# Last expert quad with the weights on the stationary side, norm transposes through a diagonal, and a finer first output projection

**Profiler page.** The page is one execution under the profiler, slowest core; times in us unless marked ns, Lnnn a source line. Parts: engine busy times, 40 slices in busy tenths (PEclk is TensorE's granted clock), DMA queues, the critical chain, the costliest instruction groups (busy, mean ns, idle before and its releaser), DMA issues.

```text
span 712.6 us, 13454 instructions
## 1 busy us (share of the span) xinstructions
PE 604.2 (85%) x5881; PEld 434.8 (61%) x5881; DVE 303.0 (43%) x701; ACT 189.8 (27%) x274; POOL 97.2 (14%) x69
## 2 busy tenths in 40 slices
PE   7999998999997696866799989999999788766954
PEld 6999996874554253443398877888655345343531
DVE  3611277572352415720279989766711111010104
ACT  4545365522200000003353123766000000000004
POOL 4786600000000000240000066000000000000000
PEclk9999999999998899989999999999999998989989
DMA  9979464899999999999992752679799999999992
GB/s 280 335 225 397 175 240 175 289 376 424 419 422 420 421 418 419 422 420 414 366 293 90 278 224 65 244 302 383 301 420 421 420 420 420 420 421 420 421 402 103
DMA packets 71384, 240.96 MB, mean 338 GB/s; under 512 B 15612, under 2 KB 40216, under 8 KB 47768
## 3 DMA queue, kind: packets, MB, share of 16 engines
q1 hardware_dynamic: 70312, 238.44, 85.6%
q10 hardware_dynamic: 1008, 1.59, 0.6%
HBM read 238.96 MB, written 1.05 MB: 337 GB/s over the span
## 4 chain that ended last, share of the span: by engine, by line
PE 40%; SPq 25%; DVE 16%; DMA 11%; issue 3%; ACT 3%; POOL 1%; DVEq 0%; POOLq 0%; ACTq 0%
SPq L541 25%; PE pair L2026 9%; PE pair L1851 6%; PE pair L1772 4%; DMA ring<-in_moe_w_up_dram 4%; DMA arena<-in_moe_w_up_dram 4%; DMA ring<-in_moe_w_gate_dram 4%; PE pair L1872 3%; PE pair L1837 3%; PE pair L1883 2%; PE bank L1772 2%; PE pair L1740 2%; DVE XN L1619 1%; PE pair L2188 1%; PE bank L2164 1%
## 5 line engine op out<-in xcount | busy, mean ns | idle before, releaser
L1851 PE MATMUL pair<-ring,arena 128*32 128x256 f32 x1392 | 139.6, 429 | 40.0 <-DMA ring<-in_moe_w_up_dram 17.1
L1851 PEld LDWEIGHTS pair<-ring,arena 128*32 128x32 f32 x1392 | 72.0, 123 | 77.4 <-issue 60.7
L1371 DVE TENSOR_TENSOR arena<-arena,pair 128x256 f32<-128x256 f32 x16 | 6.7, 421 | 234.7 <-PE pair L1851 234.6
L1851 PE MATMUL pair<-arena 128*32 128x256 f32 x304 | 74.5, 462 | 7.4 <-DMA ring<-in_moe_w_up_dram 6.3
L759 ACT ACTIVATE arena<-pair 128x512 f32<-128x512 f32 x16 | 9.6, 597 | 217.6 <-PE pair L1872 217.6
L1872 PE MATMUL pair<-ring,arena 128*32 128x512 f32 x328 | 60.2, 600 | 5.7 <-DVE arena L1376 2.8
L1837 PEld LDWEIGHTS pair<-arena,XN 128*128 128x128 f32 x512 | 58.4, 192 | 6.9 <-issue 5.8
L1837 PE MATMUL pair<-arena,XN 128*128 128x128 f32 x512 | 61.4, 278 | 1.0 <-DVE arena L1345 1.0
L2026 PE MATMUL pair<-hi_parts 128*128 128x256 f32 x208 | 60.1, 289 | 1.2 <-DVE ring_lo L1060 1.2
L644 POOL TENSOR_TENSOR ring_lo<-ring,hi_parts 128x1024 fp32r<-128x1024 f32 x23 | 57.0, 2490 | 26.5 <-ACT hi_parts L826 26.2
L826 ACT ACTIVATE hi_parts<-ring 128x1024 fp32r<-128x1024 f32 x42 | 43.4, 1054 | 27.8 <-PE pair L2026 17.6
(11 more groups left out here) (480 smaller groups left out, 1219.3 us busy)
## 6 DMA issues: line engine op xcount, KB each, us to landing
ring<-in_moe_w_gate_dram SPq DMA_DIRECT2D x48, 1024.0 KB, 22.4
ring<-in_moe_w_up_dram SPq DMA_DIRECT2D x39, 1024.0 KB, 26.0
ring<-in_moe_w_down_dram SPq DMA_DIRECT2D x36, 1024.0 KB, 26.1
ring<-in_ab_w_in_dram SPq DMA_DIRECT2D x14, 1024.0 KB, 11.4
arena<-in_moe_w_down_dram SPq DMA_DIRECT2D x11, 1024.0 KB, 19.0
arena<-in_moe_w_up_dram SPq DMA_DIRECT2D x11, 1024.0 KB, 23.6
ring<-in_cd_w_in_dram SPq DMA_DIRECT2D x10, 1024.0 KB, 12.6
arena<-in_moe_w_gate_dram SPq DMA_DIRECT2D x8, 1024.0 KB, 26.6
```

The costliest lines, as they stand in the source:

```text
L1851: ins = mm((up_ps if k else gate_ps)[cols_of[r], :], XG[:, c, cols_of[r]], w[:, c, :], start=c == 0, stop=c == KC - 1)
```

**Old kernel.**

| what | us |
|---|---|
| median of 3 runs (range) | 712.59 (712.2 to 714.22) |
| time of the profiled execution, and its span | 714.43, 712.6 |
| TensorE busy, VectorE busy, ScalarE busy | 604.2, 303.0, 189.8 |
| mean granted clock of TensorE | 0.948 |
| HBM over the span | 337 GB/s |
| layer 0, last quad: last product of the quad before starts / gate starts / down starts | 324.57 (two products, 1.02 long) / 328.04 / 344.93 |
| layer 1, last quad: gate starts / up starts / down starts | 678.68 / 688.56 / 696.51 |
| VectorE's scaling of 128 x 1024 in a norm (L1011) | 0.75 to 0.81 |
| first squares of the first norm start (L697) | 5.40 |
| layer 0's output projection starts, and its second part after the head transposes | 110.28, 124.11 |

**Task.**

```python
h = h + mixer(rmsnorm(h, norm_mix[layer]))            # layer 0: mLSTM and conv; layer 1: S5 and HGRN2
h = h + hier_moe(rmsnorm(h, norm_ffn[layer]), ...)    # both layers
out = rmsnorm(h, norm_final)

def hier_moe(xf, ...):            # 32 experts, ff = 256, two experts per token inside one group
    combine = ...                 # (tokens, 32), two nonzero weights per token
    for e in range(32):
        hid = silu(xf @ w_gate[e]) * (xf @ w_up[e])       # 1024 -> 256
        y = y + combine[:, e:e + 1] * (hid @ w_down[e])   # 256 -> 1024
```

**Modification.** In the last quad of each layer, `last_gate_or_up` goes expert by expert: it waits for one expert's matrix, takes 128 of its columns (every second one) as the stationary side and the expert's 32 token columns as the moving side, over 8 chunks, and writes the hidden block with ff on the partitions. `last_transposes` puts the two transposes of the combine weights between gate and up, into bank 0. `last_hidden` writes the product of gate and up straight into `HT`; transposes and copy of the hidden block are gone. In norms 0 and 2, VectorE scales the 128 x 128 identity instead of the 128 x 1024 rows, and TensorE multiplies the raw rows by that diagonal instead of transposing. ScalarE starts the first norm after the eighth step of the constants instead of after all of them. Layer 0's output projection begins with two of four conv heads, with the parts made in more and smaller steps and the head transposes one place earlier.

```diff
+        q_last = bank[0][:, 0:T]
...
-            act.wait_ge(consts, 1)
+            act.wait_ge(pool_step, 8)
             norm(0)
...
-                    act.wait_ge(conv_ready, NH)
-                    mix_hi(MT0, MT_hi, NH, 2 * NH)
+                    act.wait_ge(conv_ready, 2)
+                    mix_hi(MT0, MT_hi, NH, NH + 2)
...
-            for q in range(OUT0 + 1, OUT0 + 4):
+            split_hi(OUT0 + 1)
+            act.wait_ge(conv_ready, NH)
+            mix_hi(MT0, MT_hi, NH + 2, 2 * NH)
+            for q in range(OUT0 + 2, OUT0 + 5):
                 split_hi(q)
...
-                    v.tensor_scalar(XN[:, b, :], H[:, b, :], rinv[:, j:j + 1], None, ALU.mult).then_inc(xn_ready, 1)
+                    v.tensor_scalar(XN[:, b, 0:P], ident[:, :], rinv[:, j:j + 1], None, ALU.mult).then_inc(xn_ready, 1)
...
+                def last_hidden(at, wait_up):
+
+                    dve.wait_ge(*main.count("q_psum", at))
+                    for b in range(NB):
+                        v.tensor_copy(Q[:, b, :], q_last[:, b * P:(b + 1) * P]).then_inc(main.of(("ht", "q")[b]), 1)
+                    dve.wait_ge(*main.count("silu", at))
+                    wait_up()
+                    v.tensor_tensor(HT.rearrange("p c t -> p (c t)"), SG, up_ps, ALU.mult).then_inc(main.of("hid"), 1)
...
-            split_lo(OUT0)
-            mix_part(1, MT0, MT_hi, MT0_lo, NH, 2 * NH)
+                if j == 2:
+                    split_lo(OUT0)
+                    mix_part(1, MT0, MT_hi, MT0_lo, NH, NH + 2)
             split_lo(OUT0 + 1)
+            mix_part(2, MT0, MT_hi, MT0_lo, NH + 2, 2 * NH)
             split_lo(OUT0 + 2)
...
             split_lo(OUT0 + 3)
-            mix_part(2, MT0, MT_hi, MT0_lo, 0, NH)
-            for q in range(OUT0 + 4, OUT1):
+            split_lo(OUT0 + 4)
+            mix_part(3, MT0, MT_hi, MT0_lo, 0, NH)
+            for q in range(OUT0 + 5, OUT1):
                 split_lo(q)
...
-                            ins = tp(bank[2 * b + g][:, c * P:(c + 1) * P], xc[:, 4 * g + c, :], ident[:, :])
+                            to = bank[2 * b + g][:, c * P:(c + 1) * P]
+                            if k in (1, 3):
+                                ins = tp(to, xc[:, 4 * g + c, :], ident[:, :])
+                            else:
+                                ins = mm(to, xc[:, 4 * g + c, :], XN[:, b, 0:P], start=True, stop=True)
...
+                        if k == b == 0 and between:
+                            between()
                     if not stop:
                         ins.then_inc(half_used if k == 0 else done[s], 1)
-                    if k == 0 and between:
-                        between()
...
+                def last_gate_or_up(k, at, weights, wait_loaded, finish):
+
+                    for r in range(QE):
+                        wait_loaded(k, r)
+                        w = weights[k][r].rearrange("p (c q f) -> p c f q", c=KC, f=2)
+                        for f in range(2):
+                            for c in range(KC):
+                                if k == r == f == 0 and c % 4 == 0:
+                                    pe.wait_ge(*main.count("xg", at, c // 4))
+                                ins = mm((up_ps if k else gate_ps)[:, f * P + r * CAP:f * P + (r + 1) * CAP],
+                                         w[:, c, f, :], XG[:, c, cols_of[r]], start=c == 0, stop=c == KC - 1)
+                        finish(ins, k, r)
+
+                def last_transposes(at):
+
+                    pe.wait_ge(*main.count("onehot", at, 1))
+                    for b in range(NB):
+                        tp(q_last[:, b * P:(b + 1) * P], SW[:, b], ident[:, :])\
+                            .then_inc(main.of(("ht_psum", "q_psum")[b]), 1)
...
+                    if i == NQ - 1:
+                        last_gate_or_up(0, at, weights, wait_loaded, finish)
+                        last_transposes(at)
+                        last_gate_or_up(1, at, weights, wait_loaded, finish)
+                        last_down(at, weights, wait_loaded, finish)
+                        return
```

More of the change, by code:

```diff
@@ L1391, in moe @@
                     _, _, u_n, u_done = experts_of[layer][i][1][QE - 1]
-                    hidden(main, n0 + i, lambda: dve.wait_ge(u_done, u_n))
-                    if i + 1 < NQ:
+                    if i == NQ - 1:
+                        last_hidden(n0 + i, lambda: dve.wait_ge(u_done, u_n))
+                    else:
+                        hidden(main, n0 + i, lambda: dve.wait_ge(u_done, u_n))
                         gathered(main, n0 + i + 1)
-                    transposed(main, n0 + i)
+                        transposed(main, n0 + i)
                     if layer == 0 and i in preparation:
@@ L1680, in o_wait @@
                 if b == 1:
-                    mix_part(3, MT1, MT1_hi, MT1_lo, 0, NH)
+                    mix_part(4, MT1, MT1_hi, MT1_lo, 0, NH)
                 dve.wait_ge(o_ready, b + 1)
@@ L1693, in _ @@
             split_lo(OUT1 + 3)
-            mix_part(4, MT1, MT1_hi, MT1_lo, NH, 2 * NH)
+            mix_part(5, MT1, MT1_hi, MT1_lo, NH, 2 * NH)
             for q in range(OUT1 + 4, len(split)):
@@ L1720, in norm @@
                         pe.wait_ge(xn_ready, 2 * k + b + 1)
-                    xc = (H if k in (1, 3) else XN)[:, b, :].rearrange("p (q c) -> p c q", c=KC)
+                    xc = H[:, b, :].rearrange("p (q c) -> p c q", c=KC)
                     for g in range(2):
                         for c in range(4):
-                            ins = tp(bank[2 * b + g][:, c * P:(c + 1) * P], xc[:, 4 * g + c, :], ident[:, :])
+                            to = bank[2 * b + g][:, c * P:(c + 1) * P]
+                            if k in (1, 3):
+                                ins = tp(to, xc[:, 4 * g + c, :], ident[:, :])
+                            else:
+                                ins = mm(to, xc[:, 4 * g + c, :], XN[:, b, 0:P], start=True, stop=True)
                         ins.then_inc(xt_psum, 1)
@@ L1904, in signal @@
                         ins.then_inc(main.of("acc_psum") if n else left_acc, 1)
-                    pe.wait_ge(*main.count("ht", at))
+                    pe.wait_ge(*main.count("q", at))
+                    pe.wait_ge(*main.count("hid", at))
                     pe.wait_ge(left_in, 16 * QE * (layer + 1))
                     down_half(0, main, weights, finish)
-                    pe.wait_ge(*main.count("q", at))
                     combine_half(0, main, at, False, True, signal)
@@ L1952, in quad @@
                         pe.wait_ge(bct_ready, {3: 1, 5: 3, 6: 5}[i])
-                    if i + 1 < NQ:
-                        gather(main, at + 1)
+                    gather(main, at + 1)
                     transposes(main, at)
[L1956 to L1961, removed]
+                    pe.wait_ge(*main.count("xg", at + 1, 1))
+                    down(main, at, weights, wait_loaded, finish)
+                    combine(main, at, i == 0, False, lambda ins, b, n: None)
                     if layer == 0:
@@ L2085, in _ @@
             pe.wait_ge(copied0, 12)
-            pe.wait_ge(conv_ready, NH)
-            pe.wait_ge(mix_lo_ready, 1)
             for n, (pair, s, use) in enumerate(outs0):
-                if n == 2:
-                    pe.wait_ge(mix_lo_ready, 2)
+                if n < 3:
+                    pe.wait_ge(mix_lo_ready, n + 1)
                 out_parts(0, pair, s, use, OUT0 + 2 * n, n == 0, n == 3,
@@ L2226, in _ @@
                     s5_in(3)
-            pe.wait_ge(mix_lo_ready, 3)
+            pe.wait_ge(mix_lo_ready, 4)
             for n, (pair, s, use) in enumerate(outs1):
@@ L2232, in _ @@
                 if n == 2:
-                    pe.wait_ge(mix_lo_ready, 4)
+                    pe.wait_ge(mix_lo_ready, 5)
                 out_parts(4, pair, s, use, OUT1 + 2 * n, n == 0, n == 3)
```

**Predicted.** The last quads were taken as bound by the weights' arrival, then by TensorE in a chain. Sum: 712.6 + 9.7 + 10.6 + 1 - 1.3 - 3.2 = 729.4; predicted 729 us, 8 times in 10 between 717 and 750.

**After the run.** The edit cost 11.1% of the run time.

The changed kernel takes 792.31 us (median of 4 runs, 790.55 to 794.83) against 713.4 before: ratio 1.1106, 95% interval 1.1063 to 1.1149. That is 79 us slower. The profiled execution has a span of 788.8 us and a mean granted clock of 0.892 (0.948 before).

What follows compares the result with a forecast made beforehand.

Steps and rivals of the forecast that it cites:

- early first norm, finer first output: Before the first norm and output projection 0: earlier start with diagonal -1.3 us; both output waits, 1.7 + 1.5, gone, -3.2.
- norms as products with a diagonal: Norms: VectorE saves some 0.5 us, each transpose becomes a product costing double; -1.3 at the first norm, +1 at layer 1's.
- last quads with the weights stationary, at full clock: Last quad of each layer: gate and up take 128 x 0.23 = 29.4 us; +10.6 in layer 0, +9.7 in layer 1.
- a burst of five products of this shape in the routing: Routing: starts two products apart lie 0.46 us apart, so one costs 0.23, set by loading the stationary side.
- the larger risk: Last quads: with so few columns the granted clock may fall to half, up to 29 us more per layer.
- Going expert by expert: Layer 1's last quad: TensorE begins at once at 676.2 and never waits again, done at 705.7.
- The slip of layer 0: Layer 0's last quad: its +10.6 us carries through, since layer 1's mixer and the weight stream hang on it.
- The way to the other side: Last quads: stationary loads run in half the time, 0.115 us a product; each quad 5 us shorter, time about 700.

**Why the prediction was wrong.**

The forecast was 729 us (717 to 750); the kernel took 792.31. The direction was right, the size was not. Kernels between the two split the 79 us: one with the early first norm and the finer first output alone, one with the diagonal norms added, one with the new last quads too but each expert's 32 token columns passed four times over, and the change as it is. Each step is the difference of two medians:

| step | forecast, us | measured, us |
|---|---|---|
| early first norm, finer first output | -3.2 for the output, -1.3 for the first norm with its diagonal | 713.18 to 709.37: -3.8 |
| norms as products with a diagonal | +1 in layer 1 (the first norm's is in the -1.3) | 709.37 to 721.48: +12.1 |
| last quads with the weights stationary, at full clock | +20.3 | 721.48 to 744.58: +23.1 |
| the clock at half in the last quads | 0 in the sum | 744.58 to 792.31: +47.7 |

**The main cause of the measured loss is the last quads, 70.8 of 79 us, and two thirds of that is the clock.** With 32 moving columns behind every 128x128 stationary load, TensorE's granted clock went from 1.00 to 0.50 (2.4 to 1.2 GHz) three to four microseconds into the quad and stayed there, though the engine was busy without a gap. Gate and up took 51.2 us in layer 0 and 51.9 in layer 1. Streaming the same columns four times over, with the same products and the same loads, kept the clock at 1.00; the two took 2 x 15.07 = 30.1 us a quad and the kernel 744.58. A record cost no more with 128 columns than with 32 while both had the full clock (32 and 33 records in 3.5 us), so the difference is the clock's. "TensorE: Matmul & The Clock Gate" of the Trainium skill says, in "What's actually happening", that the gate sets the clock by how busy the engine has been recently. The trace agrees on the two levels; on busyness the measurement differs, for TensorE was busy 10.00 of 10.00 us by the profile at clock 0.50.

**The step that failed: that the cost of a product could be taken from a burst and multiplied.** The forecast took 0.23 us from a burst of five products of this shape in the routing and multiplied by 128, which is 29.4 us a quad. At full clock that holds, 30.1. But the burst lasted about a microsecond and came behind dense work, so its rows could not show what 51 us of the same would do to the clock. The forecast named the fall of the clock as the larger risk, for up to 29 us a layer, and left it out of the sum, where the term stood at 0, and out of the range. Its measured price is 47.7 us in the whole kernel: 42.8 in the quads by the chains (103.1 for the four groups of 128 records against 4 x 15.07 = 60.3), 3.0 in the down products of the last quad behind them (3.24 + 3.68 - 2 x 1.96), and the rest not followed.

**What held.** TensorE, not the weights' arrival, bounds the new form: eight chunks of four experts took 3.66 us side by side, 0.46 a chunk, and a chunk now takes eight loads and products one after the other, 8 x 0.235 = 1.9 us at full clock. Going expert by expert did let gate start where the quad before ended, at once instead of 2.4 us later, and the hidden block's transposes and copy did fall away; both are small beside it. The slip of layer 0 carried through to the end, as forecast. In the run with the columns repeated, the down products of layer 0 start at 358.48 against 344.93 before, 13.6 later. Layer 1's first norm adds 5.4 (7.90 - 2.06 for its products, less 0.47 for the shorter scaling), its own last quad 10.7 (31.0 against 20.3 from the end of the quad before to the down products). That makes 29.7, and layer 1's down products start 30.1 later (726.61 against 696.51), so nothing was absorbed on the way. The way to the other side that the forecast named, loads that get cheaper once many follow each other, did not occur: 0.118 us a record in the long run against 0.115 in the burst.

**The second step that failed: the price of the diagonal, +12.1 where +1 was forecast.** A transpose leaves one record at 0.12 us (1.94 us for 16 in the second norm), a product two. The forecast had that doubling. It missed that each record of the product also costs twice as much, 0.247 us, because the raw rows are read with elements eight apart; with neighbouring elements it was 0.12 and the kernel 8.75 us faster, with the same products in another order of the features. So a block went from 0.12 to 0.49 us, four times. Of the 12.1 us the distance is 8.75 and the second record, less what the shorter scaling gave, the other 3.4 (712.73 - 709.37). The clock has no part in the 0.247: nine to eleven records were in work in two microseconds at a mean granted clock of 1.00 and of 0.56 alike. "SBUF — State Buffer" of the Trainium skill, in "Door 1: The DMA port swizzle", has the rule beside which this stands: lines of 16 bytes, so that four float32 is as far as one can stride for free. The traces agree on both sides of it: the experts' weights are read two floats apart (8 bytes) at 0.118 us a record, the rows of the norm eight apart (32 bytes) at 0.247. Why the transposes, with the same eight apart, keep 0.12 a record was not tried. VectorE's shorter scaling, 0.29 us against 0.75, bought nothing in the first norm: once that norm began early, TensorE was still in the products with ones that open the kernel, and took up the norm right behind them, at 6.79 us with the short scaling (last quads as before) and at 6.90 with the long one. Before the change it had waited for the scaled rows until 8.07.

**The finer first output and the early norm were worth nearly what was forecast**, 3.8 us against 4.5: in the kernel with these two alone, the last transfer of up weights for layer 0's last quad was issued at 306.81 instead of 311.38, and its down products started at 340.31 instead of 344.93.

**What to carry to other kernels.**

When the two sides of a product are swapped, count the loads of the stationary side and the columns that pass behind each: 32 columns behind a full 128x128 load cost 1.9 us a chunk here, where four narrow tiles side by side took 0.46, and the clock fell to half while they ran. A price taken from a short burst says nothing on what a long stretch of the same does to the clock; look in the trace for a stretch as long, or put the lower clock into the range. Look at the distance between elements on the stationary side before turning a transpose into a product.

**What the runs showed of the hardware that was not expected.**

- TensorE busy without a gap lost its clock: 0.50 from about 331.7 us on, at 32 columns behind each load; with 128 columns behind the same loads it kept 1.00, and the kernel was 47.7 us faster with four times the columns.
- At clock 1.00 a record behind a 128x128 load took 0.118 us with 128 moving columns and no more with 32 (33 records in 3.5 us). At 0.50, with 32 columns, it took 0.212, 1.8 times as long. With the stationary side read 32 bytes apart it was 0.247 us, at a mean granted clock of 1.00 and of 0.56.
- A float32 product with 128 elements eight apart on the stationary side costs 0.49 us for a 128x128 block (two records), a transpose of the same rows 0.12.
